# Memory tokens and small tables on ScalarE's DMA queue in an encoder layer on eight cores

## The edit

Nine transfers (the memory tokens in five pieces, the vector of gains, the constants, the gate weights and the mask) are issued by ScalarE at the top of its program, and no longer by SyncE among the first weight tiles. Sizes, destinations and semaphores stay. The first piece of memory tokens goes ahead of the gains.

```diff
-            sp.dma_start(vcol[:], vec).then_inc(vec_landed, 16)
-
             first = wstream[0].rearrange("p (k c) -> p k c", c=CH)
-            sp.dma_start(stage[:, 0:512], memT[0, :, 0:512]).then_inc(memT_first, 16)
             sp.dma_start(raw[0][:, 0:2], first[:, 0:2]).then_inc(raw_first, 16)
-            sp.dma_start(stage[:, 512:1024], memT[0, :, 512:1024]).then_inc(memT_landed[0], 16)
             sp.dma_start(raw[0][:, 2:4], first[:, 2:4]).then_inc(raw_landed[0], 16)
             for i in range(1, 4):
-                sp.dma_start(stage[:, 1024 * i:1024 * (i + 1)], memT[i]).then_inc(memT_landed[i], 16)
                 load(i)
-            sp.dma_start(const[:], consts).then_inc(const_landed, 16)
-            sp.dma_start(gate_raw, gate_w.rearrange("p (k r) -> p k r", r=RANK)).then_inc(gate_landed, 16)
-            sp.dma_start(mask_b[:], maskb.rearrange("p (t q) -> p t q", t=NT)).then_inc(mask_landed, 16)
             for n in range(4, RAW_SLOTS):
                 load(n)
...
+            act.dma_start(stage[:, 0:512], memT[0, :, 0:512]).then_inc(memT_first, 16)
+            act.dma_start(vcol[:], vec).then_inc(vec_landed, 16)
+            act.dma_start(stage[:, 512:1024], memT[0, :, 512:1024]).then_inc(memT_landed[0], 16)
+            for i in range(1, 4):
+                act.dma_start(stage[:, 1024 * i:1024 * (i + 1)], memT[i]).then_inc(memT_landed[i], 16)
+            act.dma_start(const[:], consts).then_inc(const_landed, 16)
+            act.dma_start(gate_raw, gate_w.rearrange("p (k r) -> p k r", r=RANK)).then_inc(gate_landed, 16)
+            act.dma_start(mask_b[:], maskb.rearrange("p (t q) -> p t q", t=NT)).then_inc(mask_landed, 16)
             act.wait_ge(vec_landed, 16)
             act.activation(stat[:, 126:127], vcol[:, 0:1], ACT.Copy)
```

## The computation

```python
def reference(x, mem, ...):                       # x (1, 256, 2048), mem (1, 256, 2048)
    proj = rms_norm(x, attn_norm) @ w_in          # 2048 x 5152
    (g_q, g_k, g_v, g_r, g_f, g_b, n_q, n_k, n_v, m_q) = jnp.split(proj, split_points, axis=-1)
    y_gla = gla_group(g_q, g_k, g_v, g_r, g_f, g_b, ...)
    y_na = natten_group(n_q, n_k, n_v, ...)
    y_mem = memory_group(m_q, mem, ...)           # rms_norm(mem) @ mem_wkv gives keys and values
    x = x + jnp.concatenate([y_gla, y_na, y_mem], axis=-1) @ w_out
    h = rms_norm(x, ffn_norm)
    gate, up = jnp.split(h @ ffn_w13, 2, axis=-1)
    return x + (jax.nn.silu(gate) * up) @ ffn_w2
```

## Baseline

| what | value |
|---|---|
| time, median of 3 executions | 618.36 us (617.41 to 635.93) |
| profiled execution, its own time | 613.52 us |
| span of its slowest core | 611.7 us |
| TensorE matmul busy | 497.5 us (81%) |
| VectorE, ScalarE, GpSimd busy | 138.3, 124.9, 77.9 us |
| moved by DMA | 190.86 MB, mean 312 GB/s |
| chain that ended last | DMA 52%, TensorE 37%, VectorE 7%, GpSimd 3%, ScalarE 1% |

### Its profile

How to read it: one execution, slowest core, us unless ns; L and a number is a source line. 1 busy time by engine, 2 the same in 40 slices (tenths; PEclk the granted TensorE clock), 3 DMA queues, 4 the chain that set the end, 5 groups by cost and what they waited for, 6 DMA issues and landing times.

```text
span 611.7 us, 5830 instructions; the slowest of 8 cores (605.1 to 611.7 us)
## 1 busy us (share of the span) xinstructions
PE 497.5 (81%) x2348; PEld 241.4 (39%) x2348; DVE 138.3 (23%) x196; ACT 124.9 (20%) x211; POOL 77.9 (13%) x57
## 2 busy tenths in 40 slices
PE   0699789999999999999997676676677677767675
PEld 0488667565666666434332222222222222222221
DVE  3985982177252102102000000000000000000002
ACT  4435351384232233102100000000000000000000
POOL 3919441031141001100000000000000000000000
PEclk9889899999999999999999999999998999999999
DMA  7959846789998999999999999999999999999994
GB/s 210 326 191 313 310 163 242 265 250 304 320 336 274 324 335 347 340 342 326 339 343 343 342 344 312 348 340 347 341 344 325 343 341 344 344 332 335 337 347 170
DMA packets 27755, 190.86 MB, mean 312 GB/s; under 512 B 3216, under 2 KB 3344, under 8 KB 5328
## 3 DMA queue, kind: packets, MB, share of 16 engines
q1 hardware_dynamic: 27728, 190.48, 92.8%
HBM read 190.21 MB, written 0.26 MB: 311 GB/s over the span
## 4 chain that ended last, share of the span: by engine, by line
DMA 52%; PE 37%; DVE 7%; POOL 3%; ACT 1%; SPq 0%; issue 0%; ACTq 0%
DMA raw<-wstream 29%; DMA w_late<-wstream 16%; PE ps L877 13%; PE ps L870 11%; DMA memory<-wstream 5%; DVE w_lo L669 3%; PE ps L928 3%; PE ps L1082 2%; DVE A_lo L673 2%; PE ps L884 2%; PE ps L890 1%; DVE own_x L703 1%; POOL squares L377 1%; DMA stage<-xT 1%; PE ps L1014 1%; PE ps L991 1%
## 5 line engine op out<-in xcount | busy, mean ns | idle before, releaser
L877 PE MATMUL ps<-raw,x1T_s 128*64 128x512 f32 x296 | 73.7, 612 | 27.6 <-DMA raw<-wstream 27.6
L870 PE MATMUL ps<-w_hi,A_hi 128*128 128x512 f32 x160 | 68.0, 425 | 23.3 <-DVE w_lo L669 23.3
L683 DVE TENSOR_TENSOR hT_s<-ps,silu_g 128x256 f32<-128x256 f32 x11 | 4.7, 425 | 305.2 <-PE ps L884 305.2
L669 DVE TENSOR_TENSOR w_lo<-raw,w_hi 128x1024 fp32r<-128x1024 f32 x38 | 59.0, 1563 | 32.5 <-ACT w_hi L465 32.4
L870 PE MATMUL ps<-w_lo,A_hi 128*128 128x512 f32 x160 | 65.6, 410 | 0.0
L870 PE MATMUL ps<-w_hi,A_lo 128*128 128x512 f32 x160 | 65.5, 409 | 0.0
L877 PE MATMUL ps<-w_late,x1T_s 128*64 128x512 f32 x192 | 46.6, 605 | 18.3 <-DMA w_late<-wstream 18.2
L870 PEld LDWEIGHTS ps<-w_hi,A_hi 128*128 128x128 f32 x160 | 32.1, 200 | 38.6 <-DVE w_lo L669 26.2
L877 PEld LDWEIGHTS ps<-raw,x1T_s 128*64 128x64 f32 x296 | 17.7, 137 | 74.1 <-DMA raw<-wstream 54.8
L465 ACT ACTIVATE w_hi<-raw 128x1024 fp32r<-128x1024 f32 x38 | 39.7, 1058 | 31.0 <-PE ps L870 24.4
L877 PE MATMUL ps<-raw,own_x 128*64 128x512 f32 x160 | 39.1, 605 | 0.0
(11 more groups left out here) (174 smaller groups left out, 511.8 us busy)
## 6 DMA issues: line engine op xcount, KB each, us to landing
raw<-wstream SPq DMA_DIRECT2D x93, 1024.0 KB, 23.4
w_late<-wstream SPq DMA_DIRECT2D x32, 1024.0 KB, 33.0
A_late<-wstream SPq DMA_DIRECT2D x16, 1024.0 KB, 33.6
k_e<-wstream SPq DMA_DIRECT2D x9, 1024.0 KB, 33.7
keys_gla<-wstream SPq DMA_DIRECT2D x8, 1024.0 KB, 32.7
memory<-wstream SPq DMA_DIRECT2D x8, 1024.0 KB, 33.3
stage<-wstream SPq DMA_DIRECT2D x7, 1024.0 KB, 32.6
stage<-xT SPq DMA_DIRECT2D x4, 512.0 KB, 7.7
```

The lines of the kernel that those rows point to most:

```text
L669: dve.tensor_tensor(w_lo[:, i % UNIT_SLOTS], raw[slot[u // 2]][:, 2 * (u % 2):2 * (u % 2) + 2], w_hi[:, i % UNIT_SLOTS].bitcast(F32), ALU. ...
L870: mm = pe.matmul(ps[:, BANK[c] + t, :], tokens(2 * q + k, part, t), w[:, s, k, :], start=q == 0 and k == 0 and n == 0, stop=q == 7 and k = ...
L877: mm = pe.matmul(ps[k * TQ:(k + 1) * TQ, bank, :], stationary(k), raw[slot[u // 2]][:, 2 * (u % 2) + k, :], start=first, stop=last)
```

## A guess before measuring

Behind 300 us the kernel was taken to wait for weights (DMA share 1.00, 339 GB/s), so only the head could save: GpSimd 2 to 3 us earlier, against perhaps 0.5 us, some 2 of 618.4 us, giving 616.2 us, range 612.0 to 620.5.

## Timing with the edit

New time over old: 1.008, so slower.

The changed kernel takes 623.61 us (median of 4 executions, 621.22 to 624.84) against 617.88 us of the kernel before on the same chip. The ratio is 1.008, with a 95% interval of 1.0049 to 1.0112: some 5 us slower, where 2 us faster were forecast. One execution of the kernel before, of 635.93 us, was disturbed and is not in the ratio. In the profiled execution the slowest core's span is 622.9 us.

The account below looks back on a forecast made before the run.

Parts of the forecast that it names:

- The step that failed: Head: with their own queue the first two memory-token pieces no longer stand behind weights; GpSimd starts and ends 2 to 3 us earlier.
- the end follow the head unshortened: From head to end: only an earlier handover to the weight-bound stretch moves the end; some 2 us, all on the path.
- VectorE's token splits slow beside GpSimd: Head: a pair of A_lo operations takes 0.88 us with GpSimd idle, 4.64 us while GpSimd squares memory tokens.
- the two engines hinder each other: Head: VectorE and GpSimd hinder each other, read from A_lo pairs of 0.88 against 4.64 us; GpSimd ending earlier frees VectorE sooner.
- The opposing case: Head: ScalarE's issues take about 14 us, first weight split slips from 10.4 to about 15 us, time 623 us; no separate chance.
- ScalarE's nine issues: Head: ScalarE issues nine transfers at under 0.8 us each, about 7 us, before the weights are there.
- The first weight half: Head: the first half weight tile shares the DMA engines with tokens, a counter-term of perhaps 0.5 us.

## Review

### Why the prediction was wrong

Forecast were 616.2 us, 2 us less than before; measured were 623.6 us, a ratio of 1.008.

**The main cause.** The change puts the 38 KB of gains between the two halves of the first block of memory tokens on ScalarE's queue. The DMA engines serve the two queues row by row in turn: between 12 and 24 us SyncE's queue moved 382 packets (a packet is one row, or a short write that reports a landing) and ScalarE's 387, but 2.75 MB against 1.27, and in all 1,268 cases where the end of one row matches the start of just one other in the trace, that other row was of the other queue. So the 128 short rows of the gains each cost the tokens a turn, and in those turns weight rows of 4 and then 8 KB go ahead. The second half of the first token block landed next to weight tile 1, at 15.3 us, and the gains with the second weight half, at 11.4 us. GpSimd's first square came at 14.5 us instead of 9.7, ScalarE's first token split at 11.1 instead of 6.2, and the load of the x tokens, on the chain of work that ended last, was requested at 43.3 instead of 38.5 us (means of the cores). With this one transfer moved back to the head of SyncE's queue, and the other eight left on ScalarE's, the kernel took 614.37 us against 615.39 of the kernel before on its chip (0.9989, interval 0.9967 to 1.0011): the loss is gone.

**The step that failed** is this one: with a queue of their own the first two pieces of tokens no longer stand behind weights, and GpSimd starts 2 to 3 us earlier. It started 4.8 us later. A queue of its own is not a path of its own. It is a place in the turns, and a transfer waits for what the other queue moves in the same number of turns. Counted so (the rows of its own queue up to the block's end, and as many rows of the other queue), 2,598 KB went by the end of the first token block instead of 1,062. In the kernel before, the changed one and six variants of it, the count of 1,062 KB goes with a first square at 9.1 to 9.7 us, 1,622 KB with 11.6, 2,086 KB with 12.9 and 2,598 KB with 14.2 to 14.5.

**What held.** The prediction had the end follow the head unshortened, and it did: the mean hand-over to TensorE came 5.2 us later, and the loss is 3.0 to 6.9 us. It had VectorE's token splits slow beside GpSimd: they took 4.62 us a pair against 0.88 alone in the changed kernel as well, and in the eight kernels the request of the x tokens follows GpSimd's first square by 27.5 to 30.7 us. That the two engines hinder each other was only read from these durations; no run took GpSimd's squares away.

**The opposing case** of the prediction named a time of 623 us. That it is near is luck, for its way was another: that ScalarE's nine issues would take some 14 us. They took until 8.3 us, about as forecast, and ScalarE then stood waiting for the gains. Its late start, which goes with the gains' place too, is a part of the loss all the same. With the gains moved back and ScalarE held to 12.0 us by an added wait, the kernel took 618.37 us against 615.39 (1.0032, interval 0.9995 to 1.0068, which overlaps that without the wait), and the x tokens were requested 2.1 us later than without the wait. So of the 4.8 us by which the changed kernel requests them later, about 2 are ScalarE's by this run. The other side was seen too: with the tables alone on ScalarE's queue, ScalarE started at 5.8 us, the first square came 1.9 us later than in the kernel before, and the x tokens were requested 1.2 us later. How the two parts add up when both are late was not tried.

**The first weight half** was feared 0.5 us later; it landed at 7.5 us instead of 10.4. That gained nothing, since tokens and gains, which are needed with it, came later.

**Why even the good order gains nothing measurable.** With the gains moved back, the first block ends behind the same 1,062 KB as on one queue, and GpSimd starts at 9.1 us instead of 9.7. Two queues give the tokens turns, but one queue in the order of need had given them what they needed as soon.

### What to carry to other kernels

When transfers are spread over two queues of the same DMA engines, count rows, not bytes: with both queues busy, and transfers of 128 rows as here, the nth row of one queue goes with the nth row of the other, so a table of many short rows ahead of urgent data costs as many of the other queue's large rows. Put such a table opposite the urgent data (at the head of the other queue) or behind it. Before giving something a queue of its own, work out what lands ahead of it both ways; a single queue in the order of need may already be as good.

### What the runs showed of the hardware that was not expected

Rows of different sizes on two queues get equal turns, one row at a time: in all 1,268 pairs of rows that could be matched between 12 and 24 us the queue changed, and the counts were 382 and 387 packets in 12 us at 2.75 and 1.27 MB, and 626 and 624 packets at 2.28 and 1.90 MB when the weight rows were halved. A transfer of 38 KB in 128 rows took 10.2 us to land in second place on a queue, within 0.3 us of the 512 KB transfer in second place on the other queue. Issuing was not what held ScalarE longest: its nine issues were through at 8.3 us, and the gains landed at 11.4 us.
